# Hybrid GLA, RetNet and PEER layer: mixer steps run some slots behind TensorE, projections in quarters, swapped banks, a second home for transposed x, a new head order

### What does this kernel compute?

```python
h = h + token_mixers(rmsnorm(h, norm1_gain), ...)   # GLA and RetNet heads, 4 + 4, one w_in, one w_out
h = h + peer(rmsnorm(h, norm2_gain), ...)
out = rmsnorm(h, final_gain)[:, CHUNK:]

# GLA, chunks of 64: q~ = q*exp(bcum), k~ = k*exp(-bcum)
#   o = causal(q~ k~^T) v + q~ S ;  S = diag(a) S + k_end^T v ;  then head rmsnorm, times silu(gate)
# RetNet: rope(q), rope(k); o = (q k^T * D) v + q R * xi ;  R = gamma R + (k zeta)^T v ; layernorm, silu(gate)
# PEER, for each token and each of 8 heads:
#   s = (x w_q) subkeys^T for two sides of 128 keys; top 16 of each; top 16 of the 256 sums
#   idx, g = chosen experts, softmax(best)
#   out = sum over 8*16 experts of g * gelu(u[idx] . x) * v[idx]
```

### What does the change do?

- `ret` and `gla` have more and smaller steps: a projection of 8 k goes in four pieces of two, not two of four, and each piece is a step of its own (GLA 16 to 23 steps, RetNet 13 to 19).
- In PEER tiles 0 and 1 a mixer step that TensorE takes in slot n is taken by ScalarE in slot n + 2, by VectorE in slot n + 3, and its DMA issues in slot n + 4. The slots of the steps are given by two lists and `paced`, where they were spread evenly.
- GLA's q/k projection goes to bank 1 and its v projection to bank 0 (before the other way); the gate projection is split around the first state product; the transposes of x move ahead of those of q and k.
- Transposed x of odd tiles is kept in `gainf`'s memory, so that it has two homes; the load of the final gain moves to the end of the GLA steps.
- `ahead`: the steps of output projection, query and scores are moved to later slots, and ScalarE's copies come two slots behind instead of one.
- The head: new interleaving of `g` (GLA), `r` (RetNet), `q` (projection and queries) and `s` (search) steps; exponentials and publishing of the first tile's experts in two halves (`e`) and four parts (`p`).

```diff
-GLA_STEPS, RET_STEPS = 16, 13
+GLA_STEPS, RET_STEPS = 23, 19
-HEAD_ORDER = "gggrrggggrrggg" "rrr" "ggrgrgrgrgrr"
-LAST_ORDER = "gggrrggg" "qqqqqqqqq" "grr" "qqq" "qqqqqqqq" "q" "qqqqqqqq" "q" "ggrrgrggrgrgrgrgrr"
+HEAD_ORDER = "ggg" "rrrr" "gggg" "rrrr" "gggg" "rrrr" "gg" "r" "gggg" "r" "gg" "r" "g" "r" "g" "rg" "rg" "r"
+LAST_ORDER = ("ggg" "rrrr" "gggg" "rrrr" "q" "g" "qqqqqqqq" "ggg" "qq" "g" "q" "r" "qqqqqqqq" "r" "q"
+              "s" "qsssqsssqsssqsssqsssqsssqsssqsss" "r" "sss" "q" "e" "r" "g" "pp" "r" "ss" "gg" "sss" "g" "ss" "g" "ss" "r"
+              "sss" "gg" "ss" "r" "g" "sss" "r" "sss" "g" "sss" "r" "g" "ss" "r" "ss" "g" "r" "sssse" "pp")
+GLA_AT = (0, 0.7, 1.4, 3, 3.3, 4.3, 5.3, 7, 7.3, 8.3, 9.3, 10, 11, 12, 13, 14, 14.5, 15, 16, 17.5, 18.3, 19, 20)
+RET_AT = (0, 1, 2, 3, 4, 5, 6, 7, 8, 9, 10, 10.5, 11, 14, 15, 17.5, 18.5, 19, 20)
+ACT_BEHIND, DVE_BEHIND, SP_BEHIND = 2, 3, 4
...
+def paced(steps, tiles, last):
+    period = (last - steps[-1]) / (tiles - 1)
+    return dict(Counter(int(period * t + at) for t in range(tiles) for at in steps))
...
-WITH_GLA = Ahead(mix=4, out=range(6, 22, 2), residual=(23, 24), root=25, norm=27, rows=28,
-                 query=[*range(31, 47, 2), *range(49, 65, 2)], score=(47, 48, 65, 66), search=spread(57, range(49, 112)),
-                 exp=110, publish=114, streamed=True, mixing=spread(GLA_STEPS * 6, range(0, 126)))
-WITH_RET = Ahead(mix=18, out=range(20, 36, 2), residual=(37, 38), root=39, norm=41, rows=42,
-                 query=[*range(45, 61, 2), *range(63, 79, 2)], score=(61, 62, 79, 80), search=spread(57, range(63, 118)),
-                 exp=117, publish=121, streamed=True,
-                 mixing={**spread(RET_STEPS, range(0, 13)), **spread(RET_STEPS * 5, range(13, 114))})
+WITH_GLA = Ahead(mix=4, out=range(8, 24, 2), residual=(26, 27), root=28, norm=30, rows=32,
+                 query=[*range(36, 52, 2), *range(58, 74, 2)], score=(54, 55, 76, 77), search=spread(57, range(57, 115)),
+                 exp=117, publish=120, streamed=True, mixing=paced(GLA_AT, TILES - EARLY, 121), behind=2)
+WITH_RET = Ahead(mix=26, out=range(28, 44, 2), residual=(46, 47), root=48, norm=50, rows=52,
+                 query=[*range(56, 72, 2), *range(77, 93, 2)], score=(74, 75, 95, 96), search=spread(57, range(77, 121)),
+                 exp=122, publish=124, streamed=True, mixing=paced(RET_AT, TILES - EARLY, 121), behind=2)
...
+    def xT_of(t):
+        return gainf[:].rearrange("p (k i) -> p k i", i=P) if t % 2 else m["xT"][:]
...
-        def half_project(ps, w, src, half, skip=0):
-            for k in range(4 * half, 4 * half + 4):
+        def quarter_project(ps, w, src, quarter, skip=0):
+            for k in range(2 * quarter, 2 * quarter + 2):
...
-                pe.wait_ge(sem["S_new"], t)
-            half_project(bank[0], m["wgqk"], xT, 0, skip=q)
+                pe.wait_ge(sem["S_mid"], t)
+            quarter_project(bank[1], m["wgqk"], xT, 0, skip=q)
...
                     if mixing is not None:
-                        for _ in range(at.mixing.get(n, 0)):
+                        for _ in range(at.mixing.get(n - ACT_BEHIND, 0)):
                             next(mixing)
...
                 if mixing is not None:
-                    for _ in range(at.mixing.get(n, 0)):
+                    for _ in range(at.mixing.get(n - DVE_BEHIND, 0)):
                         next(mixing)
```

More of the change, by code:

```diff
@@ L3 @@
 from contextlib import ExitStack
+from collections import Counter
 from itertools import chain
@@ L65, with __init__ @@
 class Ahead:
-    def __init__(self, mix, out, residual, root, norm, rows, query, score, search, exp, publish, streamed=False, mixing=()):
+    def __init__(self, mix, out, residual, root, norm, rows, query, score, search, exp, publish, streamed=False, mixing=(), behind=1):
         self.mix, self.root, self.norm, self.rows, self.exp, self.publish = mix, root, norm, rows, exp, publish
@@ L73, in __init__ @@
         self.score = {n: i for i, n in enumerate(score)}
-        self.search, self.streamed, self.mixing = search, streamed, mixing
+        self.search, self.streamed, self.mixing, self.behind = search, streamed, mixing, behind
     def use_of(self, c):
@@ L231, in program @@
 def program(nc, block, io, out, m, bank, mixed, rows_T, sem):
-    cst, stat, xn, xrow, xT = m["cst"], m["stat"], m["xn"], m["xrow"], m["xT"]
+    cst, stat, xn, xrow = m["cst"], m["stat"], m["xn"], m["xrow"]
     ident, fold = cst[:, C_ID:C_ID + P], cst[:, C_FOLD:C_FOLD + HALF]
@@ L277, in rope_of, with xT_kept @@
         return ret_set(t)["rope"][:, t if t <= EARLY else t - EARLY - 1, :].unsqueeze(1)
+    def xT_of(t):
+        return gainf[:].rearrange("p (k i) -> p k i", i=P) if t % 2 else m["xT"][:]
+    def xT_kept(t):
+        return sem["xT_out"][t % 2], 16 * ((t - EARLY - 1) // 2 + 1)
     def xrow_in(t):
@@ L313, in load_ret_constants @@
                 sp.wait_ge(sem["xT_ps"], 2 * (TILES + 1))
+                sp.wait_ge(*xT_kept(TILES))
             sp.dma_start(r["rope"][:], io["rope"][:, t0:t1, :]).then_inc(sem["ret_in"], 16)
@@ L328, in keep_rows @@
             sp.wait_ge(sem["xT"], 2 * (t + 1))
-            sp.dma_start(rows_T[t - EARLY - 1], xT[:].rearrange("p k i -> p (k i)")).then_inc(sem["xT_out"], 16)
+            sp.dma_start(rows_T[t - EARLY - 1], xT_of(t).rearrange("p k i -> p (k i)")).then_inc(xT_kept(t)[0], 16)
         def load_rows(t):
@@ L335, in load_rows @@
                 sp.wait_ge(sem["xn"], TILES + 1)
-            sp.wait_ge(sem["xT_out"], 16 * (t - EARLY))
+            sp.wait_ge(*xT_kept(t))
             sp.dma_start(late["xT"][:, t % 2].rearrange("p k i -> p (k i)"), rows_T[t - EARLY - 1]).then_inc(sem["xT_in"][t % 2], 16)
@@ L412, in _ @@
         load_residual(1)
-        sp.dma_start(gainf[:], io["final_gain"].rearrange("(a d) -> a d", a=1).to_broadcast([P, D])).then_inc(sem["gainf_in"], 16)
         for c in range(CHUNK_BUFS):
@@ L418, in _ @@
             streaming(1, n, WITH_GLA)
-            for _ in range(WITH_GLA.mixing.get(n, 0)):
+            for _ in range(WITH_GLA.mixing.get(n - SP_BEHIND, 0)):
                 t, k = EARLY + 1 + done // GLA_STEPS, done % GLA_STEPS
@@ L423, in _ @@
                     load_x(t + 3)
-                if k == 9 and t == TILES:
-                    sp.wait_ge(sem["gg_ps"], TILES)
+                if k == 5 and t == TILES:
+                    sp.wait_ge(sem["gqk_ps"], TILES + 1)
                     load_weights("wrqk", late, "w_late")
                     load_rows(EARLY + 1)
-                    load_ret_constants(late, EARLY + 1, TILES + 1)
[L429 to L433, removed]
+                    load_rows(EARLY + 2)
+                if k == 10 and t == TILES:
+                    sp.wait_ge(sem["gv_ps"], TILES + 1)
+                    load_weights("wrv", late, "w_late")
+                if k == 12 and t < TILES:
+                    keep_rows(t + 1)
+                if k == 18 and t == TILES - 1:
+                    sp.wait_ge(sem["gg_ps"], TILES - 1)
+                    sp.wait_ge(*xT_kept(TILES - 1))
+                    sp.dma_start(gainf[:], io["final_gain"].rearrange("(a d) -> a d", a=1).to_broadcast([P, D]))\
+                        .then_inc(sem["gainf_in"], 16)
+                if k == 18 and t == TILES:
+                    sp.wait_ge(sem["gg_ps"], TILES)
+                    load_weights("wrg", late, "w_late")
+                    load_ret_constants(late, EARLY + 1, TILES + 1)
+                if k == GLA_STEPS - 1:
                     store_gla(t)
+        assert done == GLA_STEPS * (TILES - EARLY)
         for c in range(CHUNK_BUFS):
@@ L443, in _ @@
             streaming(2, n, WITH_RET)
-            for _ in range(WITH_RET.mixing.get(n, 0)):
+            for _ in range(WITH_RET.mixing.get(n - SP_BEHIND, 0)):
                 t, k = EARLY + 1 + done // RET_STEPS, done % RET_STEPS
                 done += 1
-                if k == 6 and t + 2 <= TILES:
+                if k == 12 and t + 2 <= TILES:
                     load_rows(t + 2)
-                if k == 12:
+                if k == RET_STEPS - 1:
                     store_ret(t)
@@ L455, in _ @@
                         load_mixed(2)
+        assert done == RET_STEPS * (TILES - EARLY)
         sp.wait_ge(sem["rg_ps"], TILES)
@@ L528, in gla @@
             q = 256 if meta else 0
+            xT = xT_of(t)
             pe.wait_ge(sem["xT"], 2 * (t + 1))
@@ L553, in gla @@
             yield
+            quarter_project(bank[1], m["wgqk"], xT, 2, skip=q)
+            yield
+            quarter_project(bank[1], m["wgqk"], xT, 3, skip=q).then_inc(sem["gqk_ps"], 1)
+            yield
             if meta:
                 pe.wait_ge(sem["w_in"]["wgv"], 16)
-            half_project(bank[1], m["wgv"], xT, 0)
-            yield
-            half_project(bank[1], m["wgv"], xT, 1).then_inc(sem["gv_ps"], 1)
+            else:
+                pe.wait_ge(sem["S_new"], t)
```

(156 more changed lines are left out.)

6 lines of the change are left out of this document (2 added, 4 removed).

### What does the profiler show before the change?

The page is one execution under the profiler, slowest core; times in us unless marked ns, Lnnn a source line. Parts: engine busy times, 40 slices in busy tenths (PEclk is TensorE's granted clock), DMA queues, the critical chain, the costliest instruction groups (busy, mean ns, idle before and its releaser), DMA issues.

```text
span 3260.8 us, 42129 instructions
## 1 busy us (share of the span) xinstructions
PE 2410.7 (74%) x12702; PEld 917.4 (28%) x12702; DVE 1913.0 (59%) x4600; ACT 1212.7 (37%) x3583; POOL 1258.2 (39%) x1092
## 2 busy tenths in 40 slices
PE   8975888777899775586678657866786678766666
PEld 4452354332334321141124111411141124111111
DVE  1255336664454666468656865686568656865554
ACT  3213544444443333333343334333433343333333
POOL 0001222222232223345444543455345544555554
PEclk9887999888999975797679778977797679776666
DMA  5135888789999779999999999999999999999997
GB/s 227 65 104 234 332 315 309 280 289 374 336 374 353 280 257 387 391 426 426 426 419 426 425 414 406 426 425 412 404 426 423 414 411 426 424 413 423 427 427 325
DMA packets 174258, 1180.59 MB, mean 362 GB/s; under 512 B 19089, under 2 KB 20258, under 8 KB 41650
## 3 DMA queue, kind: packets, MB, share of 16 engines
q0 software_dynamic: 147456, 1073.81, 81.3%
q1 hardware_dynamic: 26546, 103.74, 8.4%
HBM read 1165.94 MB, written 11.53 MB: 361 GB/s over the span
## 4 chain that ended last, share of the span: by engine, by line
DMA 37%; PE 33%; DVE 11%; issue 8%; ACT 7%; POOL 2%; SPq 2%; DVEq 0%; POOLq 0%; ACTq 0%
DMA rows<-in_peer_uv,idx_cur 34%; PE bank L807 12%; PE bank L516 10%; DVE rows L1422 4%; PE bank L733 3%; PE bank L757 3%; POOL rows L496 2%; ACT diag L1048 2%; ACT coef L1044 1%; DMA xn_next<-mixed_dram 1%; SPq L463 1%; ACT acts L1042 1%; DVE topi L1311 1%; PE bank L536 1%; SPq L465 1%
## 5 line engine op out<-in xcount | busy, mean ns | idle before, releaser
L807 PE MATMUL bank<-rows,diag 64*64 64x512 f32 x8192 | 1429.4, 783 | 746.6 <-ACT diag L1048 712.1
L496 POOL DMA_INDIRECT rows<-in_peer_uv,idx_cur x1024 | 1235.7, 1207 | 1685.7 <-PE bank L807 1408.7
L1422 DVE SCALAR_TENSOR_TENSOR rows<-rows,xn_cur 128x1024 f32<-128x1024 f32 x1024 | 1245.9, 1223 | 681.2 <-DMA rows<-in_peer_uv,idx_cur 679.4
L807 PEld LDWEIGHTS bank<-rows,diag 64*64 64x64 f32 x8192 | 282.6, 158 | 1723.1 <-issue 1710.9
L1042 ACT ACTIVATE acts<-dots 128x1 f32<-128x1 f32 x1024 | 206.6, 202 | 1427.8 <-DVE rows L1422 1398.1
L1048 ACT ACTIVATE diag<-cst,coef 128x64 f32<-128x64 f32 x1024 | 356.0, 348 | 98.5 <-ACT coef L1044 3.3
L1044 ACT ACTIVATE coef<-acts,g_cur 128x1 f32<-128x1 f32 x1024 | 301.4, 294 | 33.3
L757 PEld LDWEIGHTS bank<-xT_b,w_q 128*128 128x128 f32 x1280 | 157.2, 200 | 69.5 <-issue 61.4
L757 PE MATMUL bank<-xT_b,w_q 128*128 128x128 f32 x1280 | 172.7, 291 | 0.0
L485 POOL COPY idx_cur<-idx_next 128x16 uint32<-128x16 uint32 x64 | 22.3, 349 | 288.2 <-DVE idx_next L1389 263.4
L757 PE MATMUL bank<-xT_b,stream 128*128 128x128 f32 x768 | 109.0, 303 | 4.9 <-DMA stream<-in_peer_w_q 4.0
(11 more groups left out here) (210 smaller groups left out, 1737.7 us busy)
## 6 DMA issues: line engine op xcount, KB each, us to landing
stream<-in_peer_w_q SPq DMA_DIRECT2D x48, 512.0 KB, 6.0
rows<-in_peer_uv,idx_cur POOLq DMA_INDIRECT x1024, 14.4
stream<-in_w_out SPq DMA_DIRECT2D x24, 512.0 KB, 8.6
w_q<-in_peer_w_q SPq DMA_DIRECT2D x4, 2048.0 KB, 58.2
xrow<-in_x SPq DMA_DIRECT2D x8, 512.0 KB, 7.2
h_ring<-in_x SPq DMA_DIRECT2D x8, 512.0 KB, 8.0
xn_next<-mixed_dram SPq DMA_DIRECT2D x8, 512.0 KB, 9.0
out_dram<-h_ring SPq DMA_DIRECT2D x8, 512.0 KB, 9.3
```

The lines of the kernel that those rows point to most:

```text
L496: pool.indirect_dma_start(out=rows[:, n % RR, :], out_offset=None, in_=io["peer_uv"], in_offset=bass.IndirectOffsetOnAxis(ap=idx_cur[:, n: ...
L807: product = mm(o_ps[r][HALF * i:HALF * (i + 1), :], diag[toks, n % DR, :], rows[toks, n % RR, D + BANK * i:D + BANK * (i + 1)], start=(n = ...
L1422: V.scalar_tensor_tensor(rows[:, n % RR, 0:D], rows[:, n % RR, 0:D], 1.0, xn_cur[:], ALU.mult, ALU.mult, accum_out=dots[:, n:n + 1]).then_ ...
```

### How long did it take before?

| | |
|---|---|
| median of 3 runs | 3257.5 us |
| profiled execution | 3262.62 us, its span 3260.8 us |
| busy, share of the span | PE 74%, DVE 59%, ACT 37%, POOL 39% |
| chain that ended last | DMA 37%, PE 33%, DVE 11%, issue 8%, ACT 7% |
| gather queue (q0) | 1073.81 MB, 81.3% of 16 DMA engines' span |
| whole traffic | 1180.59 MB, mean 362 GB/s |

### What happened to the run time?

The kernel now needs 5.6% less time.

| | before | after |
|---|---|---|
| median | 3260.15 us (4 runs) | 3076.51 us (4 runs, 3075.14 to 3077.28) |
| profiled execution, its span | 3262.62 us, 3260.8 us | 3076.92 us, 3075.1 us |
| ratio | | 0.9436, 95% interval 0.942 to 0.9453 |

What follows compares the result with a forecast made beforehand. The prediction took the steady tiles as bound by the gather, untouched by the change, and the mixer tiles as slowed partly by the handover. Sum: 3257.5 - 85 - 15 = 3157 us, range 3090 to 3235.

Steps and rivals of the forecast that it cites:

- the term for the two tiles: PEER tiles carrying the mixers: about half of some 169 us of TensorE's waits for diag comes back, 85 us.
- The gap to the steady pace: Two mixer tiles, 256 slots: about 965 us where the steady pace would take 646 us, a gap of about 320 us.
- about half of it back, the other half becomes DMA time: Two mixer tiles: of about 169 us of TensorE's diag waits, 85 us is saved; weight chunks streaming there take the rest.
- the smaller pieces: Mixer tiles: projections in pieces of two k instead of four share, with steps running slots behind, in the 85 us.
- The head: Before tile 0, TensorE and VectorE work largely one after the other; running the search between mixer steps saves 15 us.
- The way to the other side: Later steps reach TensorE too late: one 3.7 us slot lost in each of 12 mixer tiles, about 3302 us; slower: 0.07.

### Why was the prediction wrong in size?

The forecast was 3157 us with a range of 3090 to 3235; the measured time is 3076.51 us, faster than the range. The direction, the place and the main mechanism were right; the term for the two tiles was half of what it should have been.

**The main cause.** In the two PEER tiles that carry mixer steps, ScalarE and VectorE had taken a mixer step in TensorE's slot, and stood still for its operands while landed rows lay ready. Taking these steps two and three slots later removes most of that: done alone on the old kernel, with its old steps (only ScalarE's streamed copies one slot and the search two slots later, as it needs), it took the two tiles from 982.7 to 811.3 us, 171.4 us less, and the kernel to 0.9486 of its time; the whole change, at 0.9436, has them at 805.0 us, 177.7 us less. With ScalarE and VectorE put back into TensorE's slot in the new kernel, the two tiles take 122.6 us longer, and the kernel is at 0.976.

**The gap to the steady pace.** The forecast counted 965 us for the 256 slots of the two tiles from paces of 3.70 and 3.85 us; the stages measure 982.7 us. That step held for the sum; the single tiles are 501.8 and 480.9 us where the paces give 474 and 493 us.

**The step that failed: "about half of it back, the other half becomes DMA time".** The forecast took TensorE's waits for the diagonal, 18% and 17% of two sampled windows, as 169 us of the two tiles, halved them without any row, and got 85 us. Measured, 177.7 us came back. The 169 us were about right: over the full tiles those waits were 190.6 us, or 174.2 us without the start of tile 0. The half was not: they fell to 51.7 us, or 29.5 us without that start, so by 83%. DMA time did appear, but at VectorE, whose waits for rows rose from 12.9 to 120.8 us; VectorE has dot products in hand now, and TensorE's whole idle time in the two tiles is 44 us.

There were rows to check the half against. Tile 0 moved 501.8 us at 316 GB/s, 158.6 MB, and tile 1 480.9 us at 330 GB/s, 158.7 MB. At the 425 GB/s of the steady window from 1400 to 1800 us each needs about 373 us, by which estimate the DMA engines left 236 us of room. TensorE was busy for 806.5 of the 982.7 us, which left 176 us. The smaller of the two was the limit to reckon with. That the 177.7 us come so close to it is partly luck, as TensorE's busy time fell too and 44 us of its idle time stayed.

**A term that was left out: TensorE's own busy time.** It fell in the two tiles from 806.5 to 761.1 us, 45 of the 178 us; idle time fell by 132 us. The two tiles hold 3992 recorded matmuls before and 3964 after, as the head and tile 2 took over a few; over the whole span, with the same matmuls, busy time fell from 2410.7 to 2365.4 us, 45 us too. The granted clock rose from 0.91 to 0.96 and from 0.87 to 0.94, that is, less of the time was spent at 1.2 GHz and more at 2.4 GHz, with fewer idle stretches ahead of the matmuls. The mean matmul of the weighted sum, as recorded, with neighbours overlapping, went from 719 to 644 ns in tile 1. That agrees with the Trainium skill ("TensorE: Matmul & The Clock Gate", Part 1, on the clock gate), by which the throttled clock is the default and activity releases it. That the clock alone makes these 45 us was not isolated; with the late steps alone on the old kernel busy time fell as well, to 746.9 us.

**The projections in smaller pieces, the two lists of slots.** The forecast gave the smaller pieces a share of the gain. With two quarters in one slot again the kernel took 0.9417 of the time before, and with its steps spread evenly 0.9432, both the same as 0.9436 within their intervals. Once the later steps are there, neither matters. In the two tiles all parts but the late steps are worth 6.3 us (811.3 less 805.0 us), and tile 2 takes that back: with it the three tiles took 1336.4 us before, 1169.2 us with the late steps alone and 1172.9 us with the whole change. With ScalarE and VectorE back in TensorE's slot, the other parts are worth 55.1 us in the two tiles, and the waits for the diagonal are 148.4 us in place of 190.6 us. The two parts cure the same waits, so their gains do not add. Which of the finer steps, their order, the banks and the second home of transposed x makes the 55 us was not tried.

**The head.** 15 us were expected from searching between mixer steps; the head is 20.7 us shorter, and TensorE's idle time in it fell from 78.0 to 51.1 us. The largest of its waits there before the change was this one (us, times, longest):

```profile
PE bank L605 <- DVE xT L1117: 35.7, 2, 34.1
```

For 34.1 us, to 267.4 us, TensorE stood for transposed x while VectorE worked through the search ahead of it. After the change its waits for transposed x are 0.8 us in the head. So that step held by the trace, though no run took the new head by itself.

**What was given back.** PEER tile 2 is 14.2 us longer, which the forecast did not have. The 8 MB of query weights that it keeps resident were asked for from 1248.0 to 1270.5 us before, ahead of tile 2's start at 1276.8 us, and from 1082.7 to 1107.3 us after, behind its start at 1078.4 us. The DMA engines moved 147.73 MB in tile 2 before and 153.07 MB after; the 5.34 MB at 418 GB/s are 12.8 us in a tile whose DMA share is 1.00. The six other kernels that were run lie between, and in all eight the tile is the longer the more it moves (149.16 MB in 357.9 us, 151.38 MB in 363.5 us, 152.72 MB in 366.6 us), at 415 to 418 GB/s. So the gain of tiles 0 and 1 with this taken off is 163.5 us.

**The way to the other side.** It was that TensorE might come to a step before the late results, one slot lost for each mixer tile, 3302 us. In the new kernel's two tiles TensorE has two waits of that kind, 1.9 us for VectorE's scaled queries and 2.7 us for its masked scores; with the late steps alone on the old kernel they come to 13.8 us.

### What carries over to other kernels?

Where engines run in order and hand a side job around inside a pipelined loop, let each engine take its step some slots after the one that feeds it, within the depth of the loop's buffers: one slot already gave 95.5 of 122.6 us here; VectorE's lag by itself gave 76.1 us and ScalarE's on top of it 46.5 us. A lag of more than three slots was not tried. Do that before cutting or placing the steps by hand. Size the gain not by a guessed share of the waits but by the floor under them, here the larger of TensorE's busy time and the bytes of the stage at the steady rate, and look in the next stage for transfers that now land there.

### What did the runs show of the hardware?

TensorE's time for the same matmuls was not constant: with 176 us of idle time in the two tiles they took 806.5 us of busy time, with 44 us 761.1 us (granted clock 0.91 and 0.87, then 0.96 and 0.94). These are the matmuls of the weighted sum in tile 1, before and then after (count, busy us, mean ns, idle before):

```profile
L807 PE MATMUL bank<-rows,diag 64*64 64x512 f32 x1032 | 163.8, 719 | 92.7 <-ACT diag L1048 92.3
```

```profile
L860 PE MATMUL bank<-rows,diag 64*64 64x512 f32 x1020 | 142.0, 644 | 20.2 <-ACT diag L1118 20.1
```

Their idle time fell by 72.5 us, and 21.8 us of busy time went with it (12 matmuls fewer in the window are some 2 us of that).
